# Where the eight modulation pieces of the first norm wait, and how the first weight piece is split

**Profiler page.** The page is one execution under the profiler, slowest core; times in us unless marked ns, Lnnn a source line. Parts: engine busy times, 40 slices in busy tenths (PEclk is TensorE's granted clock), DMA queues, the critical chain, the costliest instruction groups (busy, mean ns, idle before and its releaser), DMA issues.

```text
span 1204.9 us, 16817 instructions
## 1 busy us (share of the span) xinstructions
PE 1071.1 (89%) x5726; PEld 838.0 (70%) x5726; DVE 675.1 (56%) x1118; ACT 644.4 (53%) x1150; POOL 324.0 (27%) x274
## 2 busy tenths in 40 slices
PE   4599997897989999999799999957667998999997
PEld 1386762443956788887499999946556994778885
DVE  0333635524235899997655640066774325699894
ACT  2523531435152788886556442387774325488881
POOL 0350703002402000000535655345564720200000
PEclk9799998999888999999899999988998999899999
DMA  8834509984036999996413333465641302999983
GB/s 317 315 127 153 192 35 358 399 314 178 32 138 261 359 411 411 411 411 245 166 39 140 106 110 135 161 174 156 162 136 36 125 16 72 361 409 411 411 338 123
DMA packets 86366, 266.71 MB, mean 221 GB/s; under 512 B 7328, under 2 KB 39584, under 8 KB 73248
## 3 DMA queue, kind: packets, MB, share of 16 engines
q1 hardware_dynamic: 78496, 243.30, 54.0%
q0 software_dynamic: 2880, 12.58, 2.7%
q10 hardware_dynamic: 4928, 10.01, 2.3%
HBM read 245.68 MB, written 15.47 MB: 217 GB/s over the span
## 4 chain that ended last, share of the span: by engine, by line
PE 66%; DMA 8%; DVE 7%; ACT 7%; issue 6%; POOL 4%; SPq 1%; POOLq 0%; ACTq 0%; DVEq 0%
PE bank L1971 14%; PE bank L1973 14%; PE bank L1972 14%; PE bank L1995 4%; POOL wlo L693 3%; PE bank L2501 3%; PE bank L2052 2%; ACT whi L811 2%; DMA h_blk<-h_rows,tok_of 2%; PE bank L2240 2%; DMA raw<-stream 2%; ACT seg L1243 1%; PE bank L2215 1%; DMA raw_more<-experts 1%; PE bank L2460 1%
## 5 line engine op out<-in xcount | busy, mean ns | idle before, releaser
L693 POOL TENSOR_TENSOR wlo<-raw,whi 128x512 fp32r<-128x512 f32 x164 | 216.2, 1348 | 302.3 <-ACT whi L811 296.4
L1971 PE MATMUL bank<-hhi,whi 128*128 128x384 f32 (+1 forms) x504 | 175.1, 347 | 16.4 <-DVE hlo L1485 7.5
L1972 PE MATMUL bank<-hlo,whi 128*128 128x384 f32 (+1 forms) x504 | 172.6, 343 | 0.0
L1973 PE MATMUL bank<-hhi,wlo 128*128 128x384 f32 (+1 forms) x504 | 172.5, 342 | 0.0
L1709 DVE TENSOR_TENSOR wlo<-raw_more,whi 128x1024 fp32r<-128x1024 f32 x108 | 129.1, 1222 | 15.2 <-ACT whi L1055 13.5
L1709 DVE TENSOR_TENSOR wlo<-raw,whi 128x1024 fp32r<-128x1024 f32 x108 | 128.2, 1220 | 9.8 <-ACT whi L1055 7.4
L1055 ACT CAST whi<-raw_more 128x1024 fp32r<-128x1024 f32 x108 | 111.5, 1049 | 30.5 <-PE bank L1973 26.5
L1055 ACT CAST whi<-raw 128x1024 fp32r<-128x1024 f32 x108 | 111.3, 1053 | 22.7 <-DMA raw<-experts 12.1
L1971 PE MATMUL bank<-whi,blk_hi 128*128 128x512 f32 x288 | 115.3, 400 | 0.0
L1971 PEld LDWEIGHTS bank<-hhi,whi 128*128 128x128 f32 (+1 forms) x504 | 95.5, 189 | 26.9 <-POOL wlo L693 8.8
L1972 PE MATMUL bank<-wlo,blk_hi 128*128 128x512 f32 x288 | 113.9, 396 | 0.0
(11 more groups left out here) (345 smaller groups left out, 2027.9 us busy)
## 6 DMA issues: line engine op xcount, KB each, us to landing
raw<-stream SPq DMA_DIRECT2D x61, 1024.0 KB, 4.9
raw<-experts SPq DMA_DIRECT2D x108, 512.0 KB, 10.7
raw_more<-experts SPq DMA_DIRECT2D x108, 512.0 KB, 10.8
modw<-core_mods SPq DMA_DIRECT2D x32, 1024.0 KB, 7.3
rowb<-acs_rows SPq DMA_DIRECT2D x48, 256.0 KB, 5.2
shared<-shared SPq DMA_DIRECT2D x6, 1024.0 KB, 5.9
h_next<-h_blk SPq DMA_DIRECT2D x9, 512.0 KB, 9.3
y_rows<-y_sb ACTq DMA_DIRECT2D x9, 512.0 KB, 6.7
```

The costliest lines, as they stand in the source:

```text
L693: ins = pool.tensor_tensor(wlo[:, q % SPL, w], raw[:, pos % RAW, w], whi[:, q % SPL, w].bitcast(F32), ALU.subtract)
L1971: pe.matmul(dst, whi_, xhi_, start=first, stop=False)
L1972: pe.matmul(dst, whi_, xlo_, start=False, stop=False)
L1973: return pe.matmul(dst, wlo_, xhi_, start=False, stop=last)
```

**Timings so far.**

| | us |
|---|---|
| median of three runs | 1202.09 (1201.14 to 1205.98) |
| span of the profiled execution | 1204.9 |
| TensorE busy in it | 1071.1 (89%) |
| GpSimd busy in it | 324.0 (27%) |

**Computes.**

```python
mp = jnp.split(silu_ctx @ mod_w[l] + mod_b[l], 6, axis=-1)
...
def modulate(x, g, shift, scale):
    return rmsnorm(x, g) * (1.0 + scale) + shift
...
def attn_project(h, p):
    a_q, a_k, a_v, b_qc, b_kvc, b_kr = jnp.split(h @ p['w_in'], ATTN_SPLITS, axis=-1)
```

**Modification.** All eight pieces of the first modulation set are requested without a wait: three into `raw`, five into places of `modw`, which are idle `whi` and `wlo` buffers. The stream then starts with the weight pieces `bqc01`, `bqc2kr` and `kv01`, and the pieces of the second set stand later in the stream and later on TensorE. The first weight piece is split by output chunk: the first half by ScalarE (`whi`) and VectorE (`wlo`), the second half by GpSimd alone; the pair's first chunk waits for the first half only. ScalarE casts the second weight piece after the norm instead of before it. All chunks of `hhi` in this norm are made by VectorE. The tokens `x` are requested second on ScalarE's queue, and the waits for tables are taken apart.

```diff
 def plan_stream():
-    stream = [("mod", (0, s, m)) for s in range(1) for m in range(MOD_PIECES)]
+    stream = [("mod", (0, 0, m)) for m in range(RAW)]
...
         stream.append((kind, name))
-        if i < LATE_EARLY:
-            stream.append(("mod", (0, 1, i)))
+        if 0 <= i - 2 < LATE_EARLY:
+            stream.append(("mod", (0, 1, i - 2)))
...
+FIRST_MODS = [(0, 0, m) for m in range(RAW, MOD_PIECES)]
+FIRST_SLOTS = (0, 3, 1, 4, 2)
+WIDE_MODS = FIRST_MODS + CORE_MODS
...
+def wide_places():
+    where, uses = {}, [0] * MOD_SLOTS
+    for i, name in enumerate(WIDE_MODS):
+        slot = FIRST_SLOTS[i] if i < len(FIRST_SLOTS) else (i - len(FIRST_SLOTS)) % MOD_SLOTS
+        uses[slot] += 1
+        where[name] = (slot, uses[slot])
+    return where
...
@@ SyncE @@
-            for pos in range(AT["wo0"]):
+            for pos in range(RAW):
+                load(pos)
+            for i, name in enumerate(FIRST_MODS):
+                slot, use = WIDE_AT[name]
+                sp.dma_start(modw[:, slot, :], inp["wide_mods"][i]).then_inc(mod_in[slot], 16)
+            for pos in range(RAW, AT["wo0"]):
                 load(pos)
...
@@ GpSimd @@
-            nlow = [0]
+            nlow = [1]
+            half = slice(UNIT, PIECE)
+            pos = AT["bqc01"]
+            pool.wait_ge(raw_in[pos % RAW], 16 * (pos // RAW + 1))
+            pool.wait_ge(mod_used, 5)
+            pool.tensor_copy(whi[:, 0, half], raw[:, pos % RAW, half]).then_inc(first_pool, 1)
+            pool.wait_ge(first_pool, 1)
+            pool.wait_ge(first_low, 1)
+            pool.tensor_tensor(wlo[:, 0, half], raw[:, pos % RAW, half], whi[:, 0, half].bitcast(F32),
+                               ALU.subtract).then_inc(lo_done, 1)
...
@@ ScalarE @@
-                    if kc % 2:
+                    if phase and kc % 2:
                         act.wait_ge(h_ready, KC * phase + kc)
                         act.copy(hhi[:, kc - 1, :], hn[:, kc - 1, :]).then_inc(hhi_ready, 1)
...
-            act.dma_start(vec[:, :], inp["vec"]).then_inc(tables_in, 16)
+            act.dma_start(vec[:, :], inp["vec"]).then_inc(vec_in, 16)
+            act.dma_start(x[:, :, :], inp["xT"]).then_inc(x_in, 16)
             act.dma_start(kon[:, :], inp["kon"]).then_inc(tables_in, 16)
             act.dma_start(modb[:, :, :, :], inp["modb"]).then_inc(tables_in, 16)
-            act.dma_start(x[:, :, :], inp["xT"]).then_inc(x_in, 16)
...
             mod_rows(0)
+            pos0 = AT["bqc01"]
+            act.wait_ge(raw_in[pos0 % RAW], 16 * (pos0 // RAW + 1))
+            act.copy(whi[:, 0, 0:UNIT], raw[:, pos0 % RAW, 0:UNIT]).then_inc(hi_done, 1)
+            norm_hi(0)
             split_to("bqc2kr")
-            norm_hi(0)
...
@@ VectorE @@
             def norm(phase):
+                if phase == 0:
+                    dve.wait_ge(hi_done, 1)
+                    dve.tensor_tensor(wlo[:, 0, 0:UNIT], raw[:, AT["bqc01"] % RAW, 0:UNIT],
+                                      whi[:, 0, 0:UNIT].bitcast(F32), ALU.subtract).then_inc(first_low, 1)
...
-                        if d % 2:
+                        if d % 2 or phase == 0:
...
@@ TensorE @@
-                split_in(name)
+                if as_normed:
+                    pe.wait_ge(first_low, 1)
+                else:
+                    split_in(name)
                 for c, job in enumerate(jobs):
+                    if as_normed and c == 1:
+                        split_in(name)
...
-            pe.wait_ge(tables_in, 48)
             for m_ in range(MOD_PIECES):
                 mod_piece((0, 0, m_))
-                if m_ == 3:
+                if m_ == 4:
+                    pe.wait_ge(tables_in, 32)
                     norm_part(0, 0, KC)
             turn_mod(0, 0)
-            mod_piece(late[0])
-            mod_piece(late[1])
             pair("bqc01", [JOB["bqc0"], JOB["bqc1"]], hhi, hlo, as_normed=True)
             pair("bqc2kr", [JOB["bqc2"], JOB["bkr"]], hhi, hlo)
+            mod_piece(late[0])
             pair("kv01", [JOB["kv0"], JOB["kv1"]], hhi, hlo)
+            mod_piece(late[1])
+            pair("aq01", [JOB["aq0"], JOB["aq1"]], hhi, hlo)
             mod_piece(late[2])
-            pair("aq01", [JOB["aq0"], JOB["aq1"]], hhi, hlo)
-            mod_piece(late[3])
...
             pair("aq23", [JOB["aq2"], JOB["aq3"]], hhi, hlo)
-            mod_piece(late[4])
+            mod_piece(late[3])
...
+            mod_piece(late[4])
```

More of the change, by code:

```diff
@@ L268 @@
 CORE_MODS = [piece for pieces in PIECES_AT for piece in pieces]
-MODS = [name for kind, name in STREAM if kind == "mod"] + CORE_MODS
+FIRST_MODS = [(0, 0, m) for m in range(RAW, MOD_PIECES)]
+FIRST_SLOTS = (0, 3, 1, 4, 2)
+WIDE_MODS = FIRST_MODS + CORE_MODS
+MODS = [(0, 0, m) for m in range(RAW)] + FIRST_MODS + [(0, 1, m) for m in range(MOD_PIECES)] + CORE_MODS
 MOD_NO = {name: i for i, name in enumerate(MODS)}
 SOW_AT = {9: "sow3", 16: "sow4", 23: "sow5"}
+def wide_places():
[5 more added lines that the diff above has]
+    return where
+WIDE_AT = wide_places()
 def rope_targets(q_a, k_a, q_br, k_br):
@@ L461, in build @@
         silc_ready = sem("silc_ready")
+        vec_in, first_low, first_pool = sem("vec_in"), sem("first_low"), sem("first_pool")
         modrow_ready, mod_turned, mod_ready = sem("modrow_ready"), sem("mod_turned"), sem("mod_ready")
@@ L631, in _ @@
                     sp.wait_ge(mod_used, MOD_NO[name] - MOD_SLOTS + 1)
-                sp.dma_start(modw[:, i % MOD_SLOTS, :], inp["core_mods"][i]).then_inc(mod_in[i % MOD_SLOTS], 16)
+                slot, use = WIDE_AT[name]
+                sp.dma_start(modw[:, slot, :], inp["wide_mods"][len(FIRST_MODS) + i]).then_inc(mod_in[slot], 16)
             for pos in range(AT["wo0"], LOOP_AT[0]):
@@ L811, in split @@
                 act.copy(whi[:, q % SPL, :], raw[:, pos % RAW, :]).then_inc(hi_done, 1)
-            nsplit = [0]
+            nsplit = [1]
             def split_to(name):
@@ L879, in out_of @@
                 took(act.copy(*pairs[-1]), JOB[job])
-            act.dma_start(vec[:, :], inp["vec"]).then_inc(tables_in, 16)
+            act.dma_start(vec[:, :], inp["vec"]).then_inc(vec_in, 16)
+            act.dma_start(x[:, :, :], inp["xT"]).then_inc(x_in, 16)
             act.dma_start(kon[:, :], inp["kon"]).then_inc(tables_in, 16)
             act.dma_start(modb[:, :, :, :], inp["modb"]).then_inc(tables_in, 16)
-            act.dma_start(x[:, :, :], inp["xT"]).then_inc(x_in, 16)
             act.dma_start(asq[:, 2, 0:256], inp["lam"]).then_inc(lam_in, 16)
-            act.wait_ge(tables_in, 48)
+            act.wait_ge(vec_in, 16)
             act.wait_ge(first_by_dve, 1)
@@ L890, in _ @@
             act.wait_ge(x_in, 16)
-            norm(0, None)
-            act.wait_ge(first_by_dve, 3)
-            act.activation(lam[:, 2:4], lam[:, 0:2], ACT.Exp).then_inc(lam_exp, 1)
+            exp_and_log()
+            for kc in range(KC):
+                if kc >= SQS:
+                    act.wait_ge(sq_used, kc - SQS + 1)
+                if kc == SQS:
+                    act.wait_ge(first_by_dve, 3)
+                    act.activation(lam[:, 2:4], lam[:, 0:2], ACT.Exp).then_inc(lam_exp, 1)
+                    act.wait_ge(tables_in, 32)
+                act.activation(sq[:, sq_slot(0, kc), :], x[:, kc, :], ACT.Square).then_inc(sq_ready, 1)
+            inverse_root(rstd[:, :], JOB["norm0"], NTOK, D)
             mod_rows(0)
+            pos0 = AT["bqc01"]
+            act.wait_ge(raw_in[pos0 % RAW], 16 * (pos0 // RAW + 1))
+            act.copy(whi[:, 0, 0:UNIT], raw[:, pos0 % RAW, 0:UNIT]).then_inc(hi_done, 1)
+            norm_hi(0)
             split_to("bqc2kr")
-            norm_hi(0)
             act.wait_ge(hlo_ready, KC)
@@ L1355, in norm @@
                         else:
-                            dve.wait_ge(hhi_ready, (KC * phase // 2 + d) // 2 + 1)
+                            dve.wait_ge(hhi_ready, d // 2 + 1)
                         dve.tensor_tensor(hlo[:, d, :], hn[:, d, :], hhi[:, d, :].bitcast(F32),
@@ L1360, in _ @@
             dve.memset(silc[:, :, :], 0.0).then_inc(first_by_dve, 1)
-            dve.wait_ge(tables_in, 48)
+            dve.wait_ge(vec_in, 16)
+            dve.wait_ge(tables_in, 32)
             dve.wait_ge(lam_in, 16)
@@ L1985, in mod_piece @@
                 else:
-                    i = CORE_MODS.index(name)
-                    pe.wait_ge(mod_in[i % MOD_SLOTS], 16 * (i // MOD_SLOTS + 1))
-                    w = modw[:, i % MOD_SLOTS, :]
+                    slot, use = WIDE_AT[name]
+                    pe.wait_ge(mod_in[slot], 16 * use)
+                    w = modw[:, slot, :]
                 if m_ == 0:
@@ L2711 @@
         "stream": lay_stream(a), "vec": lay_vectors(a), "kon": kon, "katt": katt, "kmoe": kmoe, "kssd": kssd, "kcum": kcum,
-        "core_mods": np.stack([a["mod_w"][layer, m * P:(m + 1) * P, s * PIECE:(s + 1) * PIECE]
-                               for layer, s, m in CORE_MODS]),
```

(2 more changed lines are left out.)

**Outcome.** The edit hardly moved the run time (-0.40%).

The kernel took 1198.25 us (median of 8, 1196.29 to 1199.10); the kernel before, on the same chip, 1202.45 (median of 8, 1201.14 to 1205.98). The ratio is 0.9960, 95% interval 0.9949 to 0.9971: 4.2 us faster by the medians, where 8.6 were forecast. A timed run is some 2 us longer than its span: the execution profiled after has a span of 1194.3 us and is the fastest of its eight (1196.29 us). The one profiled before, with a span of 1204.9 us, was thus about as slow as the slowest of its eight (1205.98 us). So the two traces differ by 10.6 us, more than the kernels do.

What follows compares the result with a forecast made beforehand. Up to the first projection, weight-piece arrival order bounds the kernel, not any engine. Starting the second pair earlier gains 10.7 us, two moved modulation pieces give 2.1 back, leaving about 8.6: 1193.5 us, range 1189 to 1199.

Steps and rivals of the forecast that it cites:

- within 0.5%: Whole kernel: the time changes by no more than 0.5% either way; chance 0.15, against 0.79 faster and 0.06 slower.
- TensorE's wait for a piece of the second set: Before the first projections: piece requested at 43.7 us, landing at 48.4, so the first pair starts only at 50.3.
- the row of modulation is ready near 31 us: Ahead of the norm: eight pieces and tables take 29 us, sum of squares fits between; row 5 us earlier.
- the forecast's own sum: Second pair: from near 59.0 to 48.3 us, 10.7 gained; 2.1 back for two modulation pieces, about 8.6 left.
- the gains come 2 us after the row and the norm ends near 41: First norm: turning the row and the gains take 2 us, then the affine step runs at 0.93 us a chunk.
- the second weight piece on GpSimd is the new limit: Before the second pair: ScalarE's cast (1.9 us) after the norm, then GpSimd's 5.4 us, set its start near 48.3.
- the two modulation pieces moved between the pairs cost 1.04 us each: Between projection pairs: two pieces that stood ahead of the first pair give 2.1 us of the gain back.
- nothing later takes the gain: After the projections' start: no later wait was seen that takes the remaining gain of about 8.6 us.
- the clock might stay at half: First two pairs: TensorE's granted clock stays at 0.50, costing 17.5 us, about 1211 us; slower by over 0.5%: chance 0.06.

**Why the prediction was half right.**

**The main cause.** The kernel gained 4.2 us (1202.45 to 1198.25) because the waits for streamed pieces ahead of the first pair of projections are gone, and not the 8.6 that were forecast because the norm ahead of that pair ended at 47.3 us instead of near 41. VectorE bounds the norm now. With its two delays taken out (the sum of squares one modulation piece earlier, and GpSimd's subtraction beside the norm left out) the norm ended at 40.6 us and the kernel took 1192.40 us, 8.9 under the kernel before. The time lies in the forecast range of 1189 to 1199, near its end; the gain, 0.4% by the ratio, falls into the case "within 0.5%", which had a chance of 0.15.

The forecast named TensorE's wait for a piece of the second set, which landed at 48.4 us. ScalarE had a wait of its own ahead of the norm. In the kernel before the gains were ready early:

```profile
38.28 0.24 DVE L1318 SCALAR_TENSOR_TENSOR gain<-mod,vec 128x8 f32<-128x8 f32 x2
```

But ScalarE cast the second weight piece ahead of the norm's affine step, and that piece landed only at 42.5 us. So the affine step began only at 44.3 (42.1 in a second trace of the kernel before). With the change it began at 35.2. The cast put back ahead of the norm, and the moved pieces of the second set put back, were not run alone, so how the gain divides among the parts of the change is not shown.

**That the row of modulation is ready near 31 us: right as a time.** ScalarE copied it at 31.65. The eight pieces had landed by some 28.5 us (the last was requested at 4.7 and took 23.8), where 29 were forecast, but the sum of squares did not fit between them: it held TensorE to 28.9 us, and the last three pieces were multiplied back to back behind it. With the sum one piece earlier the row stood at 29.96. That the row is 5 us earlier came from one trace: in a second trace of the unedited kernel the row stood at 33.1, not at 36.3. The forecast took the baseline of its sum from one execution, with a span of 1204.9 us, where the median of the times was 1202. In the second trace the second pair began at 57.5 us and not near 59.0; from there the forecast's own sum gives 7.1 us and not 8.6. With the eight pieces sent through three buffers again and all else of the change kept, the row was ready at 33.05 us, but the first weight piece landed at 36.2 instead of 31.0, and the kernel took 1200.26 us. So the requests at once bring some 2 us (2.2 at the second pair, of which up to 0.9 may come from a longer sum of squares in that trace), by the weight piece that is queued behind them.

**That the gains come 2 us after the row and the norm ends near 41: wrong, and this is the step that failed.** The sum went along ScalarE (0.93 us a chunk; measured 0.89, done at 42.3) and had no term for VectorE. Two things held VectorE up:

- The norm's root. The sum of squares stands one piece later than before, so the root came at 30.05 us and the eight products with it ended at 34.75, while the modulation columns had been turned at 32.95. The gains came at 35.1 instead of 33. With the sum one piece earlier the affine step started 2.8 us earlier and the kernel took 1194.35 us.
- GpSimd. It subtracts the second half of the first weight piece from 36.41 to 38.75 us; `hlo` of the first chunk, begun at 36.58, ended at 39.17, 2.59 us instead of 0.56. When GpSimd began on the second weight piece at 44.15, VectorE's last cast and subtraction took 1.45 and 1.50 us instead of 0.35 and 0.56. With the first of these GpSimd operations left out, VectorE's operations were short again (the norm was done before the second began) and the kernel took 1193.92 us.

The Trainium skill, page "SBUF — State Buffer", section "Who interferes with whom", says that VectorE and GpSimd share one pair of memory ports, that a VectorE cast can need it in a two-port mode, that a VectorE operation with two inputs in SBUF contends with a GpSimd instruction that reads SBUF, and that whoever issues first keeps it for its whole instruction while the other stands still. The trace agrees for the subtraction: the `hlo` of 0.56 us ended 0.42 us after GpSimd's 2.34 us operation did, and not in proportion to its own length. In which mode the cast ran, no run here shows.

**That the second weight piece on GpSimd is the new limit, with the second pair at 48.3 us: wrong.** GpSimd had it at 49.6, while the first pair ended only near 52.2. It became the limit (waits of 0.89 and 0.90 us) only in the two runs that left GpSimd's subtraction out.

**That the two modulation pieces moved between the pairs cost 1.04 us each: right.** They took 0.99 and 1.00 us. What was missed is a small wait behind the fifth piece of that set, which now stands behind the products of `wq012` and `wq345`: the weight piece `wkv` is requested behind it in SyncE's order, at 102.65 us, lands at 109.78, and TensorE waits 0.61 us.

**That nothing later takes the gain: right but for these 0.6 us.** From the rotary products to the first store of results the kernel after needs 1008.1 us (179.4 to 1187.5), the second trace of the kernel before 1009.6 (182.2 to 1191.8).

**That the clock might stay at half: it did so only in part.** The granted clock was 0.71 from 30 to 40 us and 0.78 from 40 to 50, and 1.00 from 50 to 60. TensorE had stood idle for 6.4 us before the first product of the pair at 39.3; up to 44.2 its products took 0.52 us, at the lower of its two levels (1.2 GHz, granted 0.50), and 0.34 behind that, at the higher (2.4 GHz). It did not make the pair late: at 47.3 us TensorE, by then at the higher level, had waited 1.72 us for VectorE's last `hlo`.

The sum in the trace against the first trace of the kernel before: the second pair 59.4 to 52.2, 7.2 us gained; 2.0 given back for the two pieces and 0.6 at `wkv`; 4.9 found at the rotary products, the rest being waits between that differ by a few tenths. Against the second trace (57.5 to 52.2) it is 5.3, and 2.8 at the rotary products.

**What to carry to other kernels.**

When a wait for data is taken out, follow each engine's own list of work through the stretch behind it, and not only the engine that looked busiest: here the norm's root and GpSimd held up VectorE, which the sum had left out, and that cost half of the gain. Work given to GpSimd is not free beside VectorE; what it holds up is worth a row in the sum. And a baseline that is read from one trace should be set against the spread of the timed runs first: in this one the row of modulation stood 3.1 us and the second pair, where the gain was counted, 1.9 us later than in a second trace.

**What the runs showed of the hardware.**

A short VectorE operation beside GpSimd took about as long as GpSimd's own instruction still had to run: a cast of 128x384 went from 0.35 to 1.45 us and a subtraction from 0.56 to 1.50 beside GpSimd steps of 1.3 to 1.6 us, and the same subtraction to 2.59 us beside one of 2.34 us. The length of GpSimd's single instructions thus sets how long VectorE stands. Not every GpSimd instruction holds VectorE: with a GpSimd memset of 0.95 us beside them, the norm's eight products took 3.84 us, as without it. Requests for 8.4 MB at once, with 2.2 MB of tables beside them, moved at 417 to 419 GB/s from 10 to 30 us. Three buffers reached the same rate (422 from 10 to 15 us), but with gaps: 367 from 10 to 20 us and 270 from 20 to 30.
